# Forgetting attention: rows spread over more steps, weight splits ahead of norms, roots in pairs; the sink as a softmax column; the opening's last sum by halves

## The diff under test

- In fox the 48 rows go 7, 7, 6, 6, 8, 6, 0, 4, 4 to steps 0 to 8, and within a step they come after the logits and ahead of the transposes of the block and of the head. The last block's second half gets bank S.
- In fox ScalarE does the roots of two blocks in a row, at steps 2 and 4, and VectorE the two norms there. VectorE's splits come ahead of the norms: at steps 0, 1, 2, 3, then 8, 9, 11, 13, 14.
- In swa GpSimd copies the negated sink into two columns of the softmax's tile, so that the exponentials' own sums hold it; ScalarE's exponential of the sinks and VectorE's addition go. The splits move to later steps.
- In the conv stage the pieces of `ada_w` are taken from unit 5 on, over 22 units, in place of from 2 over 26.
- In the opening the last piece is summed in two halves, and the split of unit 0 and of the first half of h lie between the columns of the two halves.

```diff
-ROWS_STEP = {"swa": (3, 3, 2), "fox": (8,) * 6}
+ROWS_STEP = {"swa": (3, 3, 2), "fox": (7, 7, 6, 6, 8, 6, 0, 4, 4)}
...
-        from0, over = (2, 26) if n0 > 10 else (3, 27)
+        from0, over = (5, 22) if kind0 == "conv" else (2, 26) if n0 > 10 else (3, 27)
...
+            def sinks(s):
+                pool.wait_ge(nsink_done, 1)
+                pool.wait_ge(xt_done, 4 * s + 4)
+                for h in range(HEADS[KINDS[s]]):
+                    n = HEAD0[s] + h
+                    if n >= 3:
+                        pool.wait_ge(tr_done, n - 2)
+                    nc.gpsimd.tensor_copy(P_of[n % 3][:, P:P + 2 + T:T + 1],
+                                          nsink[:, h:h + 1].to_broadcast([P, 2])).then_inc(sink_set, 1)
...
# ScalarE, exps
                 if KINDS[s] == "swa":
-                    ins = nc.scalar.activation(st[:, 6:8], st[:, 2:4], ACT.Exp, bias=sink[:, h:h + 1])
+                    act.wait_ge(sink_set, h + 1)
+                    first, second = slice(0, P + 1), slice(P + 1, P + 2 + T)
...
# ScalarE, swa
-                        if t in (1, 3, 5, 7):
-                            split_through(s, 7 + (t - 1) // 2)
-                        elif t == 17:
-                            split_through(s, 11)
+                        if t in (7, 10, 12, 14, 17):
+                            split_through(s, 7 + (7, 10, 12, 14, 17).index(t))
...
# ScalarE, fox
                         attention_step(s, t)
+                        if 1 <= t < 5:
+                            block_square(s, t + 3)
                         if 3 <= t < 7:
                             block_evict(s, t + 1)
-                        if 2 <= t < 6:
-                            block_root(s, t + 2)
-                        if 1 <= t < 5:
-                            block_square(s, t + 3)
-                        if t in (5, 6):
-                            block_values(s, t - 3)
+                        if t in (2, 4):
+                            block_roots(s, t + 2)
+                        if t in (5, 8):
+                            block_values(s, 2 + t // 8)
...
# VectorE, normalise
-                if KINDS[s] == "swa":
-                    nc.vector.tensor_tensor(st[:, 4:6], st[:, 4:6], st[:, 6:8], ALU.add).then_inc(den_ready, 1)
-                    dve.wait_ge(den_ready, HEAD0[s] + 2 * h + 1)
...
# VectorE, opening
-            split_h(0, 0)
+            split_h(0, 0, (0,))
+            pro_columns(1)
+            split_h(0, 0, (1,))
...
# VectorE, fox
-                        if 2 <= t < 6:
-                            block_sums(s, t + 2)
-                            block_norm(s, t + 2)
-                        if t in (0, 1, 3, 4, 6, 8, 9, 10, 12):
-                            split_through(s, 8 + (0, 1, 3, 4, 6, 8, 9, 10, 12).index(t))
+                        if 1 <= t < 5:
+                            block_sums(s, t + 3)
+                        if t < 4:
+                            split_through(s, 8 + t)
+                        elif t in (8, 9, 11, 13, 14):
+                            split_through(s, 12 + (8, 9, 11, 13, 14).index(t))
+                        if t in (2, 4):
                             block_norm(s, t + 2)
+                            block_norm(s, t + 3)
...
# TensorE, attention_step
                     logits(s, t + 1)
+                if KINDS[s] != "moba":
+                    step_rows(s, t)
+                if block is not None:
+                    turn_block(s, block)
                 if 0 <= t - 2 < nh:
                     turn(s, t - 2)
```

More of the change, by code:

```diff
@@ L188, in build @@
         A, G, M, S = banks[0:4], banks[4:6], banks[6], banks[7]
-        P_of = [work[:, 384 * n:384 * n + 384] for n in range(3)]
-        PT_of = [work[:, 1152 + 384 * n:1536 + 384 * n] for n in range(2)]
+        P_of = [work[:, 386 * n:386 * n + 386] for n in range(3)]
+        PT_of = [work[:, 1158 + 384 * n:1542 + 384 * n] for n in range(2)]
+        FIRST, SECOND = slice(0, P), slice(P + 1, P + 1 + T)
         hid_hi = o_hi[:, 0:6, :].rearrange("p (a b) t -> p a b t", a=3)
@@ L278, in build @@
         den_ready, nm_done, tr_done = sem("den_ready"), sem("nm_done"), sem("tr_done")
+        nsink_done, sink_set = sem("nsink_done"), sem("sink_set")
         ptc_done, pv_done = sem("ptc_done"), sem("pv_done")
@@ L298, in product_bank @@
                 return A[2 + b] if t else G[b]
-            return (G[0], G[1], M)[(2 * (b - 2) + t) % 3] if KINDS[s] == "fox" else G[t]
+            if KINDS[s] == "fox":
+                return S if (b, t) == (5, 1) else (G[0], G[1], M)[(2 * (b - 2) + t) % 3]
+            return G[t]
         def logit_bank(h):
@@ L482, in load_pieces @@
                     if n < 2:
-                        pool.wait_ge(pro_step, KD)
+                        pool.wait_ge(pro_step, KD + 1)
                     else:
@@ L520, in _ @@
             by_distance(1, 16)
+            load_pieces(4)
+            sinks(3)
             load_pieces(6)
@@ L706, in exps @@
                 act.wait_ge(am_done, n + 1)
-                nc.scalar.activation(pr[:, 0:P], pr[:, 0:P], ACT.Exp, bias=st[:, 2:3], scale=-1.0, accum_out=st[:, 4:5])
-                ins = nc.scalar.activation(pr[:, P:384], pr[:, P:384], ACT.Exp, bias=st[:, 3:4], scale=-1.0,
-                                           accum_out=st[:, 5:6])
+                first, second = FIRST, SECOND
                 if KINDS[s] == "swa":
-                    ins = nc.scalar.activation(st[:, 6:8], st[:, 2:4], ACT.Exp, bias=sink[:, h:h + 1])
-                ins.then_inc(exp_done, 1)
+                    act.wait_ge(sink_set, h + 1)
+                    first, second = slice(0, P + 1), slice(P + 1, P + 2 + T)
+                nc.scalar.activation(pr[:, first], pr[:, first], ACT.Exp, bias=st[:, 2:3], scale=-1.0, accum_out=st[:, 4:5])
+                nc.scalar.activation(pr[:, second], pr[:, second], ACT.Exp, bias=st[:, 3:4], scale=-1.0,
+                                     accum_out=st[:, 5:6]).then_inc(exp_done, 1)
             def pt_copy(s, h):
@@ L894, in _ @@
                         attention_step(s, t)
+                        if 1 <= t < 5:
+                            block_square(s, t + 3)
                         if 3 <= t < 7:
                             block_evict(s, t + 1)
-                        if 2 <= t < 6:
-                            block_root(s, t + 2)
-                        if 1 <= t < 5:
-                            block_square(s, t + 3)
-                        if t in (5, 6):
-                            block_values(s, t - 3)
+                        if t in (2, 4):
+                            block_roots(s, t + 2)
+                        if t in (5, 8):
+                            block_values(s, 2 + t // 8)
                         if t in (0, 1):
                             split_through(s, 9 + t)
-                        elif t in (3, 5, 7, 8, 9, 11):
-                            split_through(s, 11 + (3, 5, 7, 8, 9, 11).index(t))
+                        elif t in (3, 7, 8, 10, 12, 14):
+                            split_through(s, 11 + (3, 7, 8, 10, 12, 14).index(t))
                         elif t == 17:
@@ L1000, in root, with split_h @@
                 nc.vector.reciprocal(rms[:, t, 4:5], rms[:, t, 3:4]).then_inc(rstd_ready, 1)
-            def split_h(b, t):
-                for h in range(2):
+            def split_h(b, t, halves=(0, 1)):
+                for h in halves:
                     n = 4 * b + 2 * t + h + 1
@@ L1113, in max_of @@
                     dve.wait_ge(tr_done, n - 2)
-                nc.vector.tensor_tensor_reduce(pr[:, 0:P], L[:, 0:P], b0, -1.0, most, ALU.add, ALU.min, st[:, 2:3])
-                nc.vector.tensor_tensor_reduce(pr[:, P:384], L[:, P:384], b1, -1.0, most, ALU.add, ALU.min,
+                nc.vector.tensor_tensor_reduce(pr[:, FIRST], L[:, 0:P], b0, -1.0, most, ALU.add, ALU.min, st[:, 2:3])
+                nc.vector.tensor_tensor_reduce(pr[:, SECOND], L[:, P:384], b1, -1.0, most, ALU.add, ALU.min,
                                                st[:, 3:4]).then_inc(am_done, 1)
@@ L1121, in normalise @@
                 dve.wait_ge(exp_done, n + 1)
-                if KINDS[s] == "swa":
-                    nc.vector.tensor_tensor(st[:, 4:6], st[:, 4:6], st[:, 6:8], ALU.add).then_inc(den_ready, 1)
-                    dve.wait_ge(den_ready, HEAD0[s] + 2 * h + 1)
                 nc.vector.reciprocal(st[:, 4:6], st[:, 4:6]).then_inc(den_ready, 1)
-                dve.wait_ge(den_ready, n + 1 + (h + 1 if KINDS[s] == "swa" else 16 if KINDS[s] == "fox" else 0))
-                nc.vector.tensor_scalar(pr[:, 0:P], pr[:, 0:P], st[:, 4:5], None, ALU.mult)
-                nc.vector.tensor_scalar(pr[:, P:384], pr[:, P:384], st[:, 5:6], None, ALU.mult).then_inc(nm_done, 1)
+                dve.wait_ge(den_ready, n + 1)
+                nc.vector.tensor_scalar(pr[:, FIRST], pr[:, FIRST], st[:, 4:5], None, ALU.mult)
```

(52 more changed lines are left out.)

## The computation

```python
# swa: 16 heads, 4 KV heads, a learnt sink per head
m = max(max(s), sink);  p = exp(s - m)
denom = sum(p) + exp(sink - m);  p = p / denom
# fox: 16 heads, a cumulative log forget gate F
q, k, v, fl = split(h @ w_in);  q, k = rmsnorm(q) * HD**-0.5, rmsnorm(k)
s = q @ k.T + F[q] - F[k];  p = softmax(causal(s))
y = (p @ v) @ w_out
```

## Baseline

| | us |
|---|---|
| median of 3 runs (1484.76 to 1490.22) | 1488.42 |
| the profiled execution's own time | 1485.89 |
| its span | 1484.1 |
| TensorE busy (95% of the span) | 1405.3 |
| VectorE busy (73%) | 1085.7 |
| ScalarE busy (49%) | 730.7 |
| GpSimd busy (9%) | 140.7 |

### One profiled run, no edit

One profiled execution on the slowest core, in us unless ns is written; L12 is line 12 of the kernel. 1 busy time (PEld: TensorE's weight loads), 2 busy tenths in 40 slices (PEclk: granted clock), 3 DMA queues, 4 the chain that ended last, 5 costly groups with the idle time before them and its releaser, 6 DMA issues.

```text
span 1484.1 us, 18511 instructions
## 1 busy us (share of the span) xinstructions
PE 1405.3 (95%) x7259; PEld 1162.7 (78%) x7259; DVE 1085.7 (73%) x1523; ACT 730.7 (49%) x1033; POOL 140.7 (9%) x199
## 2 busy tenths in 40 slices
PE   2899999999999999998999999999999989999998
PEld 1688988999878888765788887788878755788886
DVE  5878977898979997766578887788886435566444
ACT  3653464444554433776643336443447555553332
POOL 1111001111012220000011110111110000000000
PEclk9899999999999999999999999999999997999999
DMA  9876757788679997350598886788845430475552
GB/s 352 280 223 233 241 170 255 248 279 261 234 253 351 335 345 274 114 170 1 163 311 301 300 300 213 252 303 300 293 156 178 167 113 1 142 255 182 183 183 76
DMA packets 189289, 333.63 MB, mean 225 GB/s; under 512 B 8850, under 2 KB 132478, under 8 KB 188180
## 3 DMA queue, kind: packets, MB, share of 16 engines
q1 hardware_dynamic: 161392, 236.02, 47.0%
q0 software_dynamic: 27232, 96.21, 19.3%
q10 hardware_dynamic: 580, 0.23, 0.1%
HBM read 331.27 MB, written 1.15 MB: 224 GB/s over the span
## 4 chain that ended last, share of the span: by engine, by line
PE 82%; DVE 9%; ACT 5%; issue 2%; DMA 2%; SPq 0%; ACTq 0%; DVEq 0%
PE bank L1483 10%; PE bank L1485 10%; PE bank L1484 10%; PE bank L1446 8%; PE bank L1448 8%; PE bank L1447 7%; PE bank L1378 4%; PE bank L1379 4%; PE bank L1380 4%; DVE lo L972 4%; PE bank L1611 2%; PE bank L1613 2%; PE bank L1612 2%; PE bank L1684 2%; DMA V<-in_ada_w 1%
## 5 line engine op out<-in xcount | busy, mean ns | idle before, releaser
L972 DVE TENSOR_TENSOR lo<-raw,hi 128x2048 fp32r<-128x2048 f32 x215 | 491.0, 2287 | 77.0 <-ACT hi L536 76.4
L536 ACT ACTIVATE hi<-raw 128x2048 fp32r<-128x2048 f32 x215 | 405.6, 1910 | 19.3 <-DMA raw<-in_w_out 12.8
L1483 PE MATMUL bank<-hi,h_hi 128*128 128x512 f32 x704 | 278.1, 395 | 3.6 <-DVE lo L972 2.0
L1485 PE MATMUL bank<-hi,h_lo 128*128 128x512 f32 x704 | 274.5, 390 | 0.0
L1484 PE MATMUL bank<-lo,h_hi 128*128 128x512 f32 x704 | 274.2, 389 | 0.0
L1446 PE MATMUL bank<-hi,o_hi 128*128 128x512 f32 x504 | 204.3, 405 | 11.6 <-DVE lo L972 9.5
L1448 PE MATMUL bank<-hi,o_lo 128*128 128x512 f32 x504 | 197.4, 392 | 0.0
L1447 PE MATMUL bank<-lo,o_hi 128*128 128x512 f32 x504 | 196.9, 391 | 0.0
L648 ACT ACTIVATE KT<-bank 128x256 f32<-128x256 f32 x88 | 33.8, 384 | 312.9 <-PE bank L1485 312.8
L1483 PEld LDWEIGHTS bank<-hi,h_hi 128*128 128x128 f32 x704 | 132.2, 188 | 33.8 <-DVE lo L972 3.9
L1485 PEld LDWEIGHTS bank<-hi,h_lo 128*128 128x128 f32 x704 | 132.1, 188 | 28.1
(11 more groups left out here) (215 smaller groups left out, 2001.5 us busy)
## 6 DMA issues: line engine op xcount, KB each, us to landing
raw<-in_ffn_w SPq DMA_DIRECT2D x176, 512.0 KB, 5.3
ada<-in_ada_w POOLq DMA_DIRECT2D x100, 512.0 KB, 6.0
raw<-in_ffn_w SPq DMA_DIRECT2D x44, 1024.0 KB, 6.5
V<-in_ada_w POOLq DMA_DIRECT2D x76, 512.0 KB, 5.9
raw<-in_w_up SPq DMA_DIRECT2D x22, 1024.0 KB, 5.2
raw<-in_w_in SPq DMA_DIRECT2D x16, 1024.0 KB, 7.7
raw<-in_fox_w_in SPq DMA_DIRECT2D x12, 1024.0 KB, 5.2
raw<-in_w_down SPq DMA_DIRECT2D x11, 1024.0 KB, 6.5
```

The costliest lines, as they stand in the source:

```text
L536: nc.scalar.activation(hi[:, n % NS, :], raw[:, n % NS, :], ACT.Copy).then_inc(hi_ready, 1)
L972: nc.vector.tensor_tensor(lo[:, n % NS, :], raw[:, n % NS, :], hi[:, n % NS, :].bitcast(F32), ALU.subtract).then_inc(lo_ready, 1)
L1483: mm(bank[:, :], xk_hi, wh[:, i, :], start=k == 0, stop=False, skip_group_check=True)
L1485: ins = mm(bank[:, :], xk_lo, wh[:, i, :], start=False, stop=k == KD - 1, skip_group_check=True)
```

## Measured

Change in run time: -0.34%.

The changed kernel takes 1480.97 us (median of 6 runs, 1480.09 to 1482.99) against 1485.64 us for the kernel before in its 6 runs: a ratio of 0.9966, with a 95% interval of 0.9955 to 0.9978. It is faster, by about 5 us; 16 were forecast. The profiled execution took 1480.96 us, with a span of 1479.2.

The account below looks back on a forecast made before the run. TensorE was taken to bound the kernel, through its idle and half-clock time. Forgetting attention 14 us plus sliding-window attention 3 made 17: 1488.4 - 17 = 1471.4, rounded to 1472 us, range 1465 to 1482.

Parts of the forecast that it names:

- 14 us from fox: Forgetting attention: 7 us from the split wait and half clock behind it, 7 from a shorter later half-clock stretch.
- 3 from swa: Sliding-window attention: TensorE idles about 4 us in each 30; later splits and no sink exponential should give 3 us.
- nothing from the opening: Opening: an earlier first half of h is traded for a later second unit; its 4.8 us wait was given nothing.
- The removed wait: Forgetting attention, step 4: TensorE's 5.2 us wait for a split goes, with some 2 us at half clock behind it.
- The wait that should stay: Forgetting attention, ahead of head 8's logits: 3.2 us stay, the last block's eviction standing behind the same ScalarE work.
- The dense rows in steps 7 and 8: Forgetting attention: four dense rows in each step leave 5 us at half clock in place of 20; 7 us come back.
- the sum: Whole kernel: 14 us from forgetting attention plus 3 from sliding-window attention, 17 us off 1488.4, giving 1471.4, rounded to 1472.
- the feared chain: Softmax: GpSimd's sink copies, 0.7 us for each of 16 heads, stand in its chain; with clock staying down, about 1495 us.

## Looking back

### Why the forecast of 1472 us was 9 us too low

The forecast was 14 us from fox, 3 from swa, nothing from the opening, together 1472 us; 1480.97 were measured. In the profiles fox gave 4.9 us, swa 1.6, and the opening cost 2.1. The forecast was also taken off 1488.42 us, the median of three runs, where six have 1485.64: as gains, 16 us were forecast and 4.7 came. That the time still lies within the stated range, 1465 to 1482, is luck of that high base. The main cause of the small gain: the change moved the last weight split of fox from step 12, and the rounding that it needs from step 11, into one step, 14, in which VectorE must wait for ScalarE's rounding and then holds up the last head's maximum: for TensorE a new wait of 3.8 us with a half-clock stretch behind it. With that one split two steps later the kernel took 1475.59 us. The second cause is the opening's new order: with that put back as well it took 1470.78 us. Of these last 4.8 us the profiles show 2.4 in the opening and 1.7 in fox, where that edit changes nothing.

- **The removed wait was right.** TensorE's wait of 5.2 us for a split behind a norm, with some 2 us at half clock, was to go. It did; with the 48 rows put back to eight a step it stayed away too (0.43 us), so that the new lists, with the splits ahead of the norms and the roots in pairs, removed it and not the spread.
- **The wait that should stay did.** Ahead of head 8's logits TensorE still stops, for 2.34 us instead of 3.18, and as forecast until ScalarE has evicted the last block. That the same ScalarE work stands ahead of this eviction was not so: the pairing took away a table load of 1.28 us there, and from ScalarE's rounding of the output values, its step ahead of that load, to the end of the eviction 3.63 us passed before and 2.20 after.
- **The dense rows in steps 7 and 8 did what was said, a little less.** A stretch of 20 us at a clock of 0.50 was to end after about 12 dense matmuls and give 7 us back. From head 8's logits to the end of the first output unit it took 23.4 us before and 24.1 after, but with 24 dense matmuls more in it, which take about 5.5 us at full clock (0.228 us apart); so about 5 us came back, not 7. The clock fell once more just ahead of the output unit of step 10, whose 12 matmuls took 4.35 us instead of the 3.0 that such a unit takes at full clock.
- **The step that failed is the sum: it counted the waits that go and none that come.** The term of 14 us for fox took the moved splits as a gain for the early steps; the places that the later ones went to stood in it at nothing. In the tail of fox, from one output unit to the next (steps 14 to 17), the changed kernel took 13.5 us and the kernel before 7.6: 5.9 us were given back there, of roughly 13 won (5.2 and 2 at the first wait, 0.8 at the second, 5 behind it). A half-clock stretch among the first rows of the attention took 1.6 us more, and a wait for a norm 0.45.
- **The opening, set at nothing, cost 2.1 us.** The forecast named the trade, an earlier first half for a later second unit, and stopped there. TensorE started 2.3 us earlier, waited 2.0 us for unit 1, and ran two stretches at half clock where it had run one. With the order put back, the conv stage began 2.4 to 3.0 us earlier in each pair of executions whose first small matmuls ran at the same pace, and 1.1 us earlier beside the changed kernel in a pair where they did not.
- **Swa gave 1.6 us, not 3.** Its largest wait, 3.4 us for ScalarE's copy, fell to 1.5. Most of GpSimd's sink copies took 0.19 us (0.31 on average) where 0.7 was estimated, and the feared chain through them does not show: neither TensorE's waits nor ScalarE's name them. How much is due to the sinks and how much to the splits was not tried.

ScalarE's part in the pairing is visible as well: a root between exponentials costs a table load on either side, 1.28 us each in the trace. The Trainium skill, page "ScalarE: Activation LUTs", section "What ACT_TABLE_LOAD costs", has 1,283 ns for the load and a drain of about 1,380 ns on top; the load agrees, while here the next activation starts 0.01 us behind it and no drain of that size shows. One load pair saved for two blocks is 2.6 us of ScalarE. One of the loads that went lay ahead of the eviction that head 8's logits wait for; the pairing was not run by itself. With the pairing and the new splits but without the spread, TensorE waited 7.5 us for the norms, and the kernel was slower than before.

### What to carry to other kernels

A split, copy or norm that is moved off a wait lands in another step of an engine that works in order: price the place it goes to, by what stands behind it in that list and by when its own input is there. Two halves of one job, such as ScalarE's rounding and VectorE's subtraction, should not belong to the same step when the second engine has urgent work behind it. And an earlier start of the bounding engine is worth something only as far as the next thing that it needs comes early too.

### What the runs showed of the hardware

Being busy did not keep TensorE's clock up. Before the change it ran 20.0 of 20 us busy at a granted 0.50 (1.2 of 2.4 GHz), with the attention's small products and transposes until the dense matmuls began 1.8 us before the end. And after the change the clock fell with no wait ahead, in the first rows of fox, after 3.2 us of small products (64 and 4 rows deep) without a stop:
```profile
1163.79 0.38 PE L1695 MATMUL bank<-f_rows 4*128 4x256 f32 x1
1164.10 0.50 PE L1648 MATMUL bank<-hi,h_hi 128*128 128x512 f32 x1
1164.43 0.39 PE L1649 MATMUL bank<-lo,h_hi 128*128 128x512 f32 x1
1164.66 0.47 PE L1650 MATMUL bank<-hi,h_lo 128*128 128x512 f32 x1
1164.93 0.63 PE L1648 MATMUL bank<-hi,h_hi 128*128 128x512 f32 x1
1165.36 0.63 PE L1649 MATMUL bank<-lo,h_hi 128*128 128x512 f32 x1
```
From 1164.93 on the matmuls start 0.43 us apart instead of 0.23, and the granted clock from 1165 to 1168 us is 0.50. The Trainium skill, page "TensorE: Matmul & The Clock Gate", section "Wait — 56ns, not 53.3ns?", has 426.7 ns between the starts of matmuls of 512 columns at 1.2 GHz; the 0.43 us here agrees. The kernel before had the same products ahead of the same rows and kept its full clock, while all five kernels with the change lost it there in the execution profiled; why stays open.

The opening's pace varies from one execution to the next: up to its four small bias matmuls all five changed kernels are alike, and these took 1.45 us in three of them and 2.71 in two. The profile gives a granted clock of 1.00 from 31 to 34 us in all five, so that it does not show whether the clock is the cause. Between the two kernels with the opening's old order the first product came 1.7 us apart. Differences of 1 to 2 us between single executions are therefore read with care, and the verdicts above rest on waits and on the medians.
